# Attention trunk over three sequences: keys transposed on TensorE, and the work at a change of sequence put in other places

**Profile.** How to read it: one execution, slowest core, us unless ns; L and a number is a source line. 1 busy time by engine, 2 the same in 40 slices (tenths; PEclk the granted TensorE clock), 3 DMA queues, 4 the chain that set the end, 5 groups by cost and what they waited for, 6 DMA issues and landing times.

```text
span 3701.6 us, 101198 instructions; the slowest of 8 cores (3684.9 to 3701.6 us)
## 1 busy us (share of the span) xinstructions
PE 3155.6 (85%) x40712; PEld 1998.0 (54%) x41472; DVE 1616.4 (44%) x3804; ACT 3082.9 (83%) x3548; POOL 1660.7 (45%) x2093
## 2 busy tenths in 40 slices
PE   3688988848888898488999999999999999999986
PEld 1355555524555555244566666666666666666653
DVE  3556666526566655276333333333333333333322
ACT  2388888923888889234999999999999999999995
POOL 3646656436566564475343334323433334333412
PEclk9899999979999999799999999999999999999998
DMA  9812222148112111596111111011101111111101
GB/s 251 234 31 50 53 70 49 43 126 193 36 44 76 50 50 39 142 256 155 28 19 36 42 39 34 23 39 39 44 19 36 39 42 19 36 42 39 33 16 35
DMA packets 318359, 244.81 MB, mean 66 GB/s; under 512 B 253904, under 2 KB 270544, under 8 KB 317776
## 3 DMA queue, kind: packets, MB, share of 16 engines
q1 hardware_dynamic: 317904, 238.29, 25.6%
HBM read 124.46 MB, written 52.95 MB: 48 GB/s over the span
## 4 chain that ended last, share of the span: by engine, by line
PE 54%; ACT 17%; DVE 10%; SPq 6%; DMA 5%; issue 5%; POOL 3%; DVEq 0%; POOLq 0%; ACTq 0%
PE ps L814 17%; ACT R L929 16%; PE ps L835 13%; PE ps L832 12%; PE ps L768 6%; PE ps L772 4%; DVE Osb L1095 3%; DMA hTq<-R 2%; SPq L400 2%; DVE R L1140 1%; DVE sv L1109 1%; SPq L406 1%; DMA S<-mix 1%; ACT th L941 1%; DVE mix L1174 1%
## 5 line engine op out<-in xcount | busy, mean ns | idle before, releaser
L929 ACT ACTIVATE R<-ps 128x1024 bf16<-128x1024 f32 x3072 | 2863.1, 1074 | 115.8 <-PE ps L814 112.2
L832 PE MATMUL ps<-VA,R 128*128 128x65 bf16 x12288 | 1406.8, 194 | 122.1 <-DVE Osb L1095 107.1
L835 PE MATMUL ps<-VB,R 128*128 128x129 bf16 x12288 | 1475.3, 220 | 0.0
L832 PEld LDWEIGHTS ps<-VA,R 128*128 128x128 bf16 x12288 | 1049.0, 97 | 628.2 <-issue 535.6
L835 PEld LDWEIGHTS ps<-VB,R 128*128 128x128 bf16 x12288 | 1105.2, 97 | 143.5 <-issue 0.6
L814 PE MATMUL ps<-R,kT 64*128 64x256 bf16 x12288 | 1035.2, 273 | 96.4 <-ACT R L929 54.8
L528 POOL TENSOR_SCALAR sm<-sm 128x2 f32<-128x2 f32 (+2 forms) x384 | 89.4, 233 | 1531.4 <-DVE dsc L1202 1262.9
L814 PEld LDWEIGHTS ps<-R,kT 64*128 64x128 bf16 x12288 | 438.3, 94 | 389.9 <-issue 217.4
L1095 DVE COPY Osb<-ps 128x388 f32<-128x388 f32 x256 | 143.8, 562 | 996.7 <-PE ps L835 996.6
L768 PE MATMUL ps<-wqg_bf,hTq 128*128 128x512 bf16 x1565 | 478.4, 384 | 42.6 <-DVE sv L1109 14.4
L1109 DVE COPY sv<-ps 128x512 f32<-128x512 f32 x244 | 168.6, 691 | 505.8 <-PE ps L768 422.9
(11 more groups left out here) (86 smaller groups left out, 2615.4 us busy)
## 6 DMA issues: line engine op xcount, KB each, us to landing
xr<-xs SPq DMA_DIRECT2D x96, 512.0 KB, 6.1
ys<-xr SPq DMA_DIRECT2D x64, 512.0 KB, 3.0
mix<-xs SPq DMA_DIRECT2D x32, 512.0 KB, 5.3
hsc<-hTq SPq DMA_DIRECT2D x64, 256.0 KB, 5.1
hTq<-hsc SPq DMA_DIRECT2D x64, 256.0 KB, 4.9
VB<-wqg SPq DMA_DIRECT2D x16, 512.0 KB, 5.2
tabQ<-rope SPq DMA_DIRECT2D x64, 128.0 KB, 5.1
qbf<-rope SPq DMA_DIRECT2D x61, 128.0 KB, 5.3
```

The costliest lines, as they stand in the source:

```text
L832: pe.matmul(ps[:, 3072 + qt * 65:3072 + (qt + 1) * 65], lhsT=e[:, ca:ca + 128], rhs=VA[:, tile, ua, 0:65], start=(kb == 0 and kk == 0 and ...
L835: ins = pe.matmul(ps[:, 3202 + qt * 129:3202 + (qt + 1) * 129], lhsT=e[:, cb:cb + 128], rhs=VB[:, tile, i, 0:129], start=False, stop=(kb = ...
L929: ins = act.activation(out=E[g % 4], in_=ps[:, sl * 512:sl * 512 + 1024], func=AF.Exp, scale=0.125)
```

**Timings so far.**

- time, median of 3 runs: 3706.72 us (3700.99 to 3708.75)
- the profiled execution: its own time; span of its slowest core: 3703.13 us; 3701.6 us
- spans of the eight cores: 3684.9 to 3701.6 us
- TensorE matmuls busy: 3155.6 us (85% of the span)
- ScalarE busy: 3082.9 us (83%)
- VectorE, GpSimd busy: 1616.4 us (44%), 1660.7 us (45%)
- granted TensorE clock, mean of a core: 0.971 to 0.973
- exponentials: 3072 of 1074 ns
- first exponential of the three sequences: 184.1, 916.5 and 1735.8 us

**Computes.**

```python
def mixer_layer(x, l, g_norm, w_in, a_q_norm, a_k_norm, ..., b_subln, w_out):
    h = rmsnorm(x, g_norm[l])
    proj = jnp.einsum('bsd,de->bse', h, w_in[l])          # 1024 -> 3328
    qa, ka, va, ga, qb, kb, vb, gb = jnp.split(proj, IN_SPLITS, axis=-1)
    qa = axial_rope(rmsnorm(qa, a_q_norm[l]), row, col)   # 8 query heads of 64
    ka = axial_rope(rmsnorm(ka, a_k_norm[l]), row, col)   # 2 key heads of 64
    oa = gqa_attention(qa, ka, va) * jax.nn.silu(ga)
    qb = rope(qb, pos)                                    # 4 heads, 2 maps of 64
    kb = rope(kb, pos)
    ob = diff_attention(qb, kb, vb, lam)                  # softmax map 1 - lam * map 2
    ob = rmsnorm(ob, b_subln[l]) * (1.0 - lam_init) * jax.nn.silu(gb)
    mixed = jnp.concatenate([oa, ob], axis=-1)
    return x + jnp.einsum('bse,ed->bsd', mixed, w_out[l])

def reference(x_prompt, x_sample, ...):                   # 16 x 2048 and 8 x 4096 tokens
    return (rmsnorm(mixer_layer(x_prompt, ...), g_final),
            rmsnorm(mixer_layer(x_sample, ...), g_final))
```

**Patch.**

- In the last block of a sequence the x tiles 0 to 2 of the next one are loaded, squared, scaled and transposed; more x tiles are loaded behind them, into memory that is free by then.
- The scaled key and value weights stay in the upper half of `kT`, which the two short sequences and the first 16 tiles of the long one don't write. They are read back from HBM once, into `R`, from tile 11 of the long sequence on, for its tiles 16 to 31.
- The four output projections of a sequence's last block, their sums and the final norm run between key tiles 2 to 5 of the next sequence; only the last sequence has them at its end.
- Keys are transposed by five TensorE transposes for each tile and copied to `kT` by ScalarE; only the last two tiles of a sequence still go by DMA.
- The rotary tables hold 32 values of each kind instead of 64, read twice by a broadcast; signs are in a subtraction.
- At the start x tiles and weights are loaded in another order, and the output weights are staged and scaled after the first key stage instead of in it.
- The first queries use other banks, and two side units of the first block are placed earlier.

```diff
...
+                    if b == 0 and j < 2:
+                        st = m * (w // 2) // 16
...
-        self.tail = [unit("O", e, 0, 0, 7), unit("O", e, 0, 1, 0), unit("O", e, 1, 0, 1), unit("O", e, 1, 1, 2)]
+        self.last = last
+        banks = (7, 0, 1, 2) if last else (0, 0, 0, 0)
+        self.tail = [unit("O", e, j // 2, j % 2, banks[j]) for j in range(4)]
...
+    def tail_after(self, T, nt):
+        if nt <= 8:
+            return self.tail if T == 2 else []
+        return [self.tail[T - 2]] if 2 <= T < 6 else []
...
-    rope_d = nc.dram_tensor("rope", [SMAX, 256], F32, kind="ExternalInput").ap()
+    rope_d = nc.dram_tensor("rope", [SMAX, 128], F32, kind="ExternalInput").ap()
...
-    wsc = nc.dram_tensor("wsc", [128, 8, KVW], BF16, kind="Internal").ap()
+    wsc = nc.dram_tensor("wsc", [128, 5, 2048], BF16, kind="Internal").ap()
...
-    wout = sb("wout_bf", [128, 8, 1024], BF16)
-    wqg = sb("wqg_bf", [128, 8, QGW], BF16)
+    W = sb("W", [128, 8 * (QGW + 1024)], BF16)
+    wqg = W[:, 0:8 * QGW].rearrange("p (k c) -> p k c", k=8)
+    wout = W[:, 8 * QGW:].rearrange("p (k c) -> p k c", k=8)
...
-    wkv = R[:, 0:8 * KVW].rearrange("p (k c) -> p k c", k=8)
+    wkv = [kT[:, :, 2048:4096], R[:, 0:8 * KVW].rearrange("p (a b) -> p a b", a=5)]
...
+    x_at = [svt[:, 0:1024], svt[:, 1024:2048], xq[2], R[:, 0:2048].bitcast(F32), R[:, 2048:4096].bitcast(F32),
+            xq[2], xq[3], R[:, 0:2048].bitcast(F32), R[:, 2048:4096].bitcast(F32), R[:, 6144:8192].bitcast(F32)]
+    def xk(T):
+        return x_at[T] if T < 10 else xq[(T - 8) % 4]
+    wkv32 = W[:, 0:16 * KVW].bitcast(F32).rearrange("p (k c) -> p k c", k=8)
...
+    def keys_read(eng, sq, T):
+        if T >= 2:
+            eng.wait_ge(s_kt, turned(sq, T - 2))
+        else:
+            eng.wait_ge(d_kT[T % 2], 16 * sq.idx)
...
+        def load_x(sq, T):
+            i = T % 4
+            if sq.idx and T < 2:
+                sp.wait_ge(s_gate, gate_count(sqs[sq.idx - 1].units_of("GB")[-1]))
+                sp.wait_ge(s_qf, 4 * sq.blk0)
+            elif sq.idx and T == 2:
+                for t in range(2):
+                    sp.wait_ge(d_mT[t], 16 * (sq.blk0 - 1))
+            elif sq.idx and T in (3, 4):
+                sp.wait_ge(s_pv, sq.it0)
+            elif sq.idx and T == 6:
+                for t in range(2):
+                    sp.wait_ge(d_mT[t], 16 * sq.blk0)
+            elif sq.idx and T == 9:
+                sp.wait_ge(s_mb, sq.head0)
+                sp.wait_ge(s_ma, 8 * sq.blk0)
+            elif sq.idx and T in (12, 13):
+                sp.wait_ge(d_y[T - 12], 16 * sq.blk0)
+            if T >= 5 and T != 6:
+                sp.wait_ge(s_h, sq.tile0 + {5: 3, 7: 4, 8: 5, 9: 6, 10: 7, 11: 8}.get(T, T - 3))
+            r0 = sq.base + T * 128
+            sp.dma_start(out=xk(T), in_=xs[r0:r0 + 128, :]).then_inc(d_x[i], 16)
+        def load_tab(sq, T):
+            if T >= 4:
+                sp.wait_ge(s_kq, sq.tile0 + T - 3)
+            elif sq.idx:
+                for t in range(2):
+                    sp.wait_ge(d_qT[t], 16 * sq.blk0)
+                if T == sq.nt - 1:
+                    sp.wait_ge(s_ma, 8 * sq.blk0)
+                    sp.wait_ge(s_ob, sq.head0)
+            sp.dma_start(out=tab_k(sq, T), in_=rope_d[T * 128:(T + 1) * 128, :]).then_inc(d_tk[T % 4], 16)
+        def turn_h(sq, T):
+            g = sq.tile0 + T
+            sp.wait_ge(s_h, g + 1)
+            if g >= 4:
+                sp.wait_ge(s_p3, g - 3)
+                sp.wait_ge(d_hs[T % 4], 16 * (g // 4))
+            if T < 4 and sq.idx:
+                sp.wait_ge(s_side, sqs[sq.idx - 1].units_of("GB")[-1].u + 1)
+            sp.dma_start_transpose(out=hTq[:, (T % 4) // 2, T % 2, :, :], in_=h[T % 2]).then_inc(d_hT[T % 4], 16)
...
+        for T in range(2):
+            load_x(first, T)
         for k in range(8):
             sp.dma_start(out=wkv32[:, k, :], in_=wkv_d[:, k, :]).then_inc(d_wk[k], 16)
+            if k == 3:
+                load_x(first, 2)
+                load_tab(first, 0)
...
-            if j % 2 == 0:
-                c = j // 2
-                if c >= 2:
-                    sp.wait_ge(p_wo, c - 1)
-                sp.dma_start(out=wst32[:, 2 + c % 2, :], in_=wout_d[:, c, :]).then_inc(d_st[2 + c % 2], 16)
+        def stage_out(c):
+            if c >= 2:
+                sp.wait_ge(p_wo, c - 1)
+            sp.dma_start(out=wst32[:, 2 + c % 2, :], in_=wout_d[:, c, :]).then_inc(d_st[2 + c % 2], 16)
...
-            def load_x(T):
-                i = T % 4
-                if T >= 4:
-                    sp.wait_ge(s_h, sq.tile0 + T - 3)
-                elif sq.idx == 0:
-                    if i < 2:
-                        sp.wait_ge(v_set, 2)
-                elif i < 2:
-                    sp.wait_ge(d_y[i], 16 * sq.blk0)
-                else:
-                    for t in range(2):
-                        sp.wait_ge(d_mT[t], 16 * sq.blk0)
-                r0 = sq.base + T * 128
-                sp.dma_start(out=xk[i], in_=xs[r0:r0 + 128, :]).then_inc(d_x[i], 16)
...
-            for T in range(min(4, sq.nt)):
-                load_x(T)
-            if sq.idx:
-                sp.wait_ge(s_pv, sq.it0)
-                sp.wait_ge(s_mb, sq.head0)
-                for k in range(8):
-                    sp.dma_start(out=wkv[:, k, :], in_=wsc[:, k, :]).then_inc(d_wr[k], 16)
-            for T in range(min(4, sq.nt)):
-                load_tab(T)
+            prev = sqs[sq.idx - 1] if sq.idx else None
             if sq.idx == 0:
+                for T in range(3):
+                    turn_h(sq, T)
+                for T in range(1, 4):
+                    load_tab(sq, T)
+                for T in range(3, min(5, sq.nt)):
+                    load_x(sq, T)
                 sp.dma_start(out=gfin[:], in_=gfin_d).then_inc(d_gf, 16)
-                sp.wait_ge(v_wk, 4)
-                sp.wait_ge(a_wk, 4)
-                sp.dma_start(out=wsc, in_=wkv).then_inc(d_ws, 16)
                 stage(0)
                 stage(1)
...
-            for T in range(min(2, sq.nt)):
-                turn_h(T)
             for T in range(sq.nt):
-                if T + 4 < sq.nt:
-                    load_x(T + 4)
+                if sq.idx and T == min(6, sq.nt - 1):
+                    store_y(prev, prev.nb - 1, 0)
+                if sq.idx and T == min(8, sq.nt - 1):
+                    store_y(prev, prev.nb - 1, 1)
+                if T + 5 < sq.nt and not (sq.idx and T == 0):
+                    load_x(sq, T + 5)
                 if T >= 1 and T + 3 < sq.nt:
-                    load_tab(T + 3)
+                    load_tab(sq, T + 3)
+                if T == 3 and sq.idx == 0 and len(sqs) > 1:
+                    sp.wait_ge(v_wk, 4)
+                    sp.wait_ge(a_wk, 4)
+                    sp.dma_start(out=wsc, in_=wkv[0]).then_inc(d_ws, 16)
+                if T == 11 and sq.nt > 16:
+                    sp.wait_ge(d_ws, 16)
+                    sp.wait_ge(s_h, sq.tile0 + 10)
+                    sp.wait_ge(s_side, prev.tail[-1].u + 1)
+                    for a in range(5):
+                        sp.dma_start(out=wkv[1][:, a, :], in_=wsc[:, a, :]).then_inc(d_wr[a], 16)
                 sp.wait_ge(d_hT[T % 4], 16 * ((sq.tile0 + T) // 4 + 1))
                 sp.dma_start(out=hsc[sq.tile0 + T], in_=hTq[:, (T % 4) // 2, T % 2, :, :]
                              ).then_inc(d_hs[T % 4], 16)
-                if T >= 1:
+                if T == sq.nt - 1:
                     turn_k(T - 1)
-                if T + 2 < sq.nt:
-                    turn_h(T + 2)
+                if T + 3 < sq.nt:
+                    turn_h(sq, T + 3)
...
+            nxt = sqs[sq.idx + 1] if not sq.last else None
             for b in range(sq.nb):
+                if b == 0 and sq.idx == 0:
+                    for c in range(8):
+                        stage_out(c)
                 if b >= 1 and b + 1 < sq.nb:
                     load_hq(b + 1)
                 if b + 1 < sq.nb:
                     load_tq(b + 1)
                 if b >= 1:
-                    load_res(b - 1)
+                    load_res(sq, b - 1)
+                if nxt and b + 1 == sq.nb:
+                    for T in range(2):
+                        load_x(nxt, T)
+                    for T in range(3):
+                        load_tab(nxt, T)
                 for t in range(2):
                     if b >= 1:
                         turn_mix(b - 1, t)
                     if b + 1 < sq.nb:
                         turn_q(b + 1, t)
+                if nxt and b + 1 == sq.nb:
+                    load_x(nxt, 2)
+                    for T in range(2):
+                        turn_h(nxt, T)
                 if b >= 1:
-                    store_y(b - 1)
-            load_res(sq.nb - 1)
+                    for t in range(2):
+                        store_y(sq, b - 1, t)
+            load_res(sq, sq.nb - 1)
+            if nxt:
```

(201 more changed lines are left out.)

173 lines of the change are left out of this document (85 added, 88 removed).

**Forecast.** It took the changes of sequence as a serial drain, the third key stage and start as DMA-bound, TensorE as the next limit; 86 + 16 + 21 = 123 us gained gives 3583 us, range 3550 to 3622.

**Effect.** The kernel now needs 2.8% less time.

The changed kernel runs at 0.9721 times the kernel before (95% interval 0.9698 to 0.9745): 3601.1 and 3607.5 us against a median of 3707.7 us, about 103 us less. The forecast was 3583 us, range 3550 to 3622.

A forecast was written before the change was run, and what follows sets the result against it.

The forecast's parts named there:

- The wait at each change: At each change of sequence: 58.9 us serial drain cut to 5, outputs return 8, three squares about 3; 43 us net.
- The key tiles: Third key stage: DMA stops being the limit, a tile goes from 5.6 to perhaps 5.2 us, 19 us for 48 tiles.
- The 3 us for reading the weights back: Cost of reading the weights back, taken off the 19 us of the key tiles.
- The start: DMA-bound start: output-weight loads (about 15 us) and 14 key transposes leave; 25 us taken, less 4 for GpSimd scaling.
- The changes of sequence: Both changes of sequence together, 43 us net each: 86 us gained.
- The tiles: Faster key tiles: 19 us for 48 tiles less 3 for reading weights back, 16 us gained.
- The strongest way to end slower: TensorE waits for GpSimd's rotation and ScalarE's copy each key tile: 7.6 us a tile, 128 us lost, about 3730 us; slower 0.03.

**Why the prediction was right.**

**The main cause.** The time went down because the serial end of a sequence no longer stands between its last exponential and the first keys of the next. In the kernel before this wait is 58.8 and 58.0 us; in the changed kernel 1.5 and 1.7. With the whole serial end put back into the changed kernel the waits are 58.7 and 57.4 us again and the kernel takes 3651.7 us instead of 3587 us: 65 us of a gain of some 120 us, all on one chip. The rest is the start (the first exponential 30 us earlier) and faster key tiles (25 us in the two later key stages).

**The parts hide each other.** Outputs at the end again cost about 20 us, tiles prepared after the end 7, weights read back 10, and all of them together with the loads behind the stores 65. One part alone is partly covered. The load of x tile 3 must wait for the last values, and ScalarE squares that tile before it copies the keys of tile 0. So TensorE, which has to transpose those keys, waits for them in tile 2, and tile 3 starts only some 21 us after the last exponential however early the first three are ready. A wait of 11 us ahead of them takes this one away, and costs about half.

**The wait at each change.** The prediction left 5 us of 58.9, put the outputs at 8 us between the key tiles and three squares at 3 us on ScalarE, so 43 us net. The wait was forecast well, even too high. What came back was undersized: about 25 us in each key stage and attention instead of 11. The key stage with outputs is 21.3 us longer than without the overlap (101.1 against 79.8 us in the second). The four output units are 7 us of it. The step that was at nothing in the sum is the wait of TensorE, which works in order, for the keys that it has to transpose: 2.8 to 3.9 us in tile 2, behind the load of x tile 3, then up to 2.0 us in tile 6 and 5.1 to 6.7 us in tile 8, where the final norms, of 6.1 and 5.3 us with two operations each, stand in GpSimd's queue ahead of the keys. Behind each the matmuls are slower for a while, with a granted clock of 0.60 in the 7 us after a wait of 5.1 us. The two intervals of tiles 2 and 8 are 11 to 13 and 12.5 to 14.2 us instead of 4.6. With the overlap undone the two attention stages were 1.7 and 4.9 us shorter; with the squares alone moved out of them, 1.3 and 3.8.

**The key tiles.** The prediction took a tile from 5.6 to 5.2 us, with TensorE as the next limit, 19 us for 48 tiles. The limit was named rightly, its size was too cautious: with TensorE busy for 73.4 of 74 us a tile takes 4.6 to 4.7 us. The 5.6 us were a whole stage of 175 us divided by its 31 intervals; the last of these, with the first queries in it, takes 14 to 18 us, and the others 5.2 to 5.4 us on average. So a plain tile gained some 0.5 to 0.8 us, and the last interval 3.6 and 5.2 us, together 11.3 and 14.1 us in the two key stages. The 3 us for reading the weights back in the long key stage were too few: while that transfer runs, two intervals take 8.3 to 11.8 and 6.0 to 7.3 us, some 7 us over two plain tiles. With the keys transposed by DMA again the kernel took about 20 us more, 11 of them in the long key stage. The Trainium skill, "VectorE: DVE Perf Modes", section "Rules for kernel authors", advises TensorE for a 128x128 transpose if a destination in PSUM will do, else the crossbar of the DMA. The trace agrees here: five transposes take 0.33 us of TensorE for a tile and are worth the copy that ScalarE has to add.

**The start.** Forecast were 25 us, from 15 for the output weights and 14 for the key transposes, less 4 for GpSimd's work in the attention. The first exponential came 33.6 us earlier, and 30.5 us in a second set of runs of the changed kernel. But both terms were too high: with the output weights back in the stage it came 9.2 us later, with the key transposes on DMA 7.3 us, and GpSimd's work cost the attention 0.7 us. Of the 30.5 us some 14 stand in no term of the prediction. The first key matmul starts at 29.9 us instead of 48.7, and neither of those two kernels moved it (30.8 and 30.2 us). In the changed kernel x is loaded ahead of the weights, and the first matmuls wait for the weights piece by piece; that this is the cause is likely, but no run undid it alone.

**Why the sum still held.** It is in part luck. The changes of sequence were put at 86 us and gave 64, when the kernel is set against itself with the serial end put back. The tiles were put at 16 and gave 25, the start at 21 and gave about 28. The errors of some 22 and 16 us stand against each other. With that the kernel takes 3584.7 and 3589.4 us in the second set of runs, beside the forecast of 3583. In the first it took 3601.1 and 3607.5, because TensorE had a lower granted clock on six of the eight cores: the same eight matmuls took 2.10 us there and 1.73 in the second set. The two cores that kept their clock had spans of 3578.6 and 3569.5 us, within the 3572.7 to 3587.8 us of the second set or just below.

**The strongest way to end slower** was that TensorE, in order, waits for GpSimd's keys in each tile. It does wait for them, but only in three tiles of a change, some 12 us in all; in most of the others it runs without a gap, at 4.6 us a tile and not 7.6.

**What to carry to other kernels.**

Where stages of work follow each other, follow the chain from the last instruction of one to the first of the next, and move all its links, loads, preparation, outputs and weights; one link moved alone gains little as long as another takes as long. What is moved into the next stage goes into the queue of some engine there: short pieces on the engine with slack, and long ones (here two GpSimd operations of 2.4 to 3.4 us) not ahead of what the busiest engine waits for next. And look for the first load that can't be issued before the end, and for what stands behind it in the order of an engine: here ScalarE's square of x tile 3 held up the keys of tile 0. That a later square, or later norms, would give back the 12 us is not tried.

**What the runs showed of the hardware.**

The granted TensorE clock of the same program differed between two runs and between cores of one run. Just after the second key stage, in the same stretch of their spans, core 5 and then core 7 of the first profile:

```profile
860.00:900.00 40.00, 37.84 (x437) 23.37 (x438) 16.71 (x42) 32.99 (x37) 7.96 (x11) 0.81 0.04 14
```

```profile
860.00:900.00 40.00, 37.75 (x501) 23.93 (x497) 26.66 (x54) 36.04 (x39) 25.78 (x30) 1.00 0.04 8
```

What the engine did before is the same in both, keys without a rest; in the second set of runs the clock was 1.00 after the same work, as core 4 shows:

```profile
870.00:1000.00 130.00, 116.48 (x1518) 74.59 (x1544) 83.62 (x176) 113.78 (x124) 77.66 (x91) 1.00 0.19 48
```

The Trainium skill, "TensorE: Matmul & The Clock Gate", Part 1, names a third state of 13/16 (0.8125), which takes the whole die. The 0.81 of core 5 agrees with that size; that core 7, of the same die, was at 1.00 does not agree with a limit for the whole die, and no run here shows what sets it.

In the kernel before, TensorE was at 0.67 between 760 and 790 us, in the wait of 58 us, where it was busy for 8 of 30 us, and at 0.94 over the key tiles behind it (835 to 925 us). The mean clock of a core was 0.971 to 0.973 and is 0.983 to 0.986 in the changed kernel's second set of runs, since the stretches of rest are gone: with the serial end put back it is 0.972 to 0.977.
